# A transformer layer on eight cores: K instead of Q rides with the input, and the front of the kernel is put in another order

## The diff under test

The four K pieces travel with the input and are multiplied whole, and so is the first Q piece, which now has a transfer of its own. The other three Q pieces and the four P pieces are split in halves, each half with its own semaphore count. `dist` and `rate` have a transfer of their own, ahead of P; the rest of the tables comes behind P. On the engines the work on k goes ahead of that on q, the third P piece ahead of the scores, both sets of exponentials ahead of the copy of u, the attention ahead of the halo part of the pooling, and the mixing into the first output piece, between its second and its third block.

```diff
-PIECES = [("Q", j, 0, 2 * BANK) for j in range(4)]
-PIECES += [("K", j, 0, BANK) for j in range(4)]
+PIECES = [("K", j, 0, BANK) for j in range(4)]
+PIECES += [("Q", j, 0, 2 * BANK) for j in range(4)]
...
-WHOLE = {AT["Q", j, 0] for j in range(4)}
-HALVED = {AT["O", 1, 0], AT["O", 0, 0]}
-
-RING_START = 3
-FRONT_SLOT = [None] * LEADS + [(0, j * BANK) for j in range(4)] + [(1 + j // 2, j % 2 * 2 * BANK) for j in range(4)]
+WHOLE = {AT["K", j, 0] for j in range(4)} | {AT["Q", 0, 0]}
+HALVED = {AT["Q", j, 0] for j in range(1, 4)} | {AT["P", j, 0] for j in range(4)} | {AT["O", 1, 0], AT["O", 0, 0]}
+
+RING_START = 4
+FRONT_SLOT = [None] * LEADS + [(j // 2, j % 2 * 2 * BANK) for j in range(8)]
...
-T_DIST, T_RATE, T_HALO = 0, 2 * P, 3 * P
-T_MAP = T_HALO + GROUPS * HALO
+    return X_WORDS + BANK + (0 if j else N_COLS)
+
+
+E_DIST, E_RATE, EARLY_WORDS = 0, 2 * P, 3 * P
+T_HALO, T_MAP = 0, GROUPS * HALO
...
+def split_count(i, h=1):
+
+    parts = lambda j: 0 if j in WHOLE else 2 if j in HALVED else 1
+    return sum(parts(j) for j in range(i)) + (h + 1 if i in HALVED else parts(i))
...
-    return (AT["K", 3, 0], AT["P", 1, 0], AT["P", 3, 0])[n] if n < RING_START else i - slots
+    return LEADS + 2 * n + 1 if n < RING_START else i - slots
...
-            for i in range(LEADS, FRONT - 1):
+            for i in range(LEADS, FRONT):
+                if i == AT["P", 0, 0]:
+                    sp.dma_start(early, early_d).then_inc(early_in, 16)
                 load_piece(i)
             sp.dma_start(tables, tables_d).then_inc(tables_in, 16)
-            for i in range(FRONT - 1, FIRST_MLP):
+            for i in range(FRONT, FIRST_MLP):
...
-            inverse_root(q_var, q_r, 8, q_var_ready, q_r_ready)
             inverse_root(k_var, k_r, 4, k_var_ready, k_r_ready)
 
-            pool.wait_ge(tables_in, 16)
+            pool.wait_ge(early_in, 16)
             for g, w in enumerate(WINDOWS):
                 nc.gpsimd.tensor_scalar(out=band[:, g, :], in0=rate, scalar1=1.0 / w, scalar2=None,
                                         op0=ALU.max).then_inc(band_steps, 1)
+            inverse_root(q_var, q_r, 8, q_var_ready, q_r_ready)
...
-            high_part(4)
-            high_part(5)
-            high_part(6)
+            half_high(5, 0)
+            half_high(5, 1)
+            square_k()
+            half_high(6, 0)
+            half_high(6, 1)
+            half_high(7, 0)
+            half_high(7, 1)
+            halo_high()
+            scale_distances(0)
+            half_high(8, 0)
+            half_high(8, 1)
+            copy_values()
             square_q()
-            high_part(7)
-            halo_high()
-            high_part(8)
-            high_part(9)
-            high_part(10)
-            square_k()
-            copy_values()
-            scale_distances(0)
+            half_high(9, 0)
+            half_high(9, 1)
+            copy_kT()
+            half_high(10, 0)
+            half_high(10, 1)
+            half_high(11, 0)
+            half_high(11, 1)
             scale_distances(1)
             copy_qT()
-            high_part(11)
-            copy_kT()
             half_high(12, 0)
             exponentials(0)
+            exponentials(1)
             copy_u_own()
-            exponentials(1)
+            copy_pT(0)
             half_high(12, 1)
-            copy_pT(0)
+            copy_pT(1)
             copy_u_halo()
-            copy_pT(1)
             half_high(13, 0)
+            b_high()
             copy_pooled()
-            b_high()
             a_high()
             half_high(13, 1)
             high_part(14)
...
             def half_low(i, h):
-                dve.wait_ge(half_hi[i], h + 1)
-                words = slice(h * 2 * BANK, (h + 1) * 2 * BANK)
+                dve.wait_ge(w_hi, split_count(i, h))
+                words = slice(h * width(i) // 2, (h + 1) * width(i) // 2)
                 nc.vector.tensor_tensor(out=lo_of(i)[:, words], in0=raw_of(i)[:, words],
                                         in1=hi_of(i)[:, words].bitcast(F32),
-                                        op=ALU.subtract).then_inc(half_lo[i], 1)
+                                        op=ALU.subtract).then_inc(w_lo, 1)
 
...
+            gain_x(3)
             add_squares(2)
-            gain_x(3)
             x_low(3)
             add_squares(3)
             join_squares()
-            low_part(4)
-            low_part(5)
+            half_low(5, 0)
+            half_low(5, 1)
             input_variance()
+            half_low(6, 0)
+            half_low(6, 1)
+            key_sums()
+            half_low(7, 0)
+            half_low(7, 1)
+            halo_low()
+            half_low(8, 0)
+            half_low(8, 1)
+            key_norm()
             query_sums()
-            low_part(6)
-            low_part(7)
-            halo_low()
-            low_part(8)
+            half_low(9, 0)
+            half_low(9, 1)
+            half_low(10, 0)
+            half_low(10, 1)
             query_norm()
-            low_part(9)
-            low_part(10)
-            key_sums()
-            key_norm()
-            low_part(11)
+            half_low(11, 0)
+            half_low(11, 1)
             softmax_head(0)
             softmax_head(1)
+            half_low(12, 0)
             softmax_tail(0)
-            half_low(12, 0)
             softmax_tail(1)
             half_low(12, 1)
             half_low(13, 0)
...
             def project_kv(j):
 
                 i = AT["K", j, 0]
-                weights_ready(i)
-                pe.wait_ge(x_lo_ready, j + 1)
-                hi, lo = blocks(i, 2 * P)
+                landed(pe, i)
+                pe.wait_ge(x_gained, j + 1)
                 for n in range(2):
                     k = 2 * j + n
                     for c in range(2):
-                        out, tokens = bank[KV_B[c]][:, 0:2 * P], slice(c * CHUNK, c * CHUNK + P)
-                        last = passes(out, x_hi[:, k, tokens], x_lo[:, k, tokens], hi[:, n, :], lo[:, n, :],
-                                      k == 0, k == KT - 1)
+                        last = nc.tensor.matmul(bank[KV_B[c]][:, 0:2 * P], x_gain[:, k, c * CHUNK:c * CHUNK + P],
+                                                raw_of(i)[:, n * 2 * P:(n + 1) * 2 * P],
+                                                start=k == 0, stop=k == KT - 1)
                 last.then_inc(w_used, 1)
 
             def project_u(j):
                 i = AT["P", j, 0]
-                weights_ready(i)
                 hi, lo = blocks(i, BANK)
                 for n in range(2):
+                    weights_ready(i, n)
                     k = 2 * j + n
                     last = passes(bank[U_B], x_hi[:, k, own], x_lo[:, k, own], hi[:, n, :], lo[:, n, :], k == 0, k == KT - 1)
                 if j == 3:
...
 
             def project_q(j):
                 i = AT["Q", j, 0]
-                landed(pe, i)
-                pe.wait_ge(x_gained, j + 1)
+                if i in WHOLE:
+                    landed(pe, i)
+                    pe.wait_ge(x_gained, j + 1)
+                    for n in range(2):
+                        last = nc.tensor.matmul(bank[Q_B], x_gain[:, n, own], raw_of(i)[:, half_cols(n)],
+                                                start=n == 0, stop=False)
+                    last.then_inc(w_used, 1)
+                    return
+                pe.wait_ge(x_lo_ready, j + 1)
+                hi, lo = blocks(i, BANK)
                 for n in range(2):
+                    weights_ready(i, n)
                     k = 2 * j + n
-                    last = nc.tensor.matmul(bank[Q_B], x_gain[:, k, own], raw_of(i)[:, half_cols(n)],
-                                            start=k == 0, stop=k == KT - 1)
+                    last = passes(bank[Q_B], x_hi[:, k, own], x_lo[:, k, own], hi[:, n, :], lo[:, n, :],
+                                  False, k == KT - 1)
                 last.then_inc(w_used, 1)
 
             def transpose_k():
...
                 if (half, dh) == (1, 0):
                     pe.wait_ge(b_hi, 1)
                     for n in range(4):
+                        if n in between:
+                            between[n]()
                         if n % 2 == 0:
-                            pe.wait_ge(half_lo[i], n // 2 + 1)
+                            weights_ready(i, n // 2)
                         nc.tensor.matmul(bank[X1_B[dh]], abT_hi[:, 4 + n, :], hi[:, n, :], start=n == 0, stop=False)
                         nc.tensor.matmul(bank[X1_B[dh]], abT_hi[:, 4 + n, :], lo[:, n, :], start=False, stop=False)
                     pe.wait_ge(b_lo, 1)
...
                     if n in between:
                         between[n]()
                     if i in HALVED and n % 2 == 0:
-                        pe.wait_ge(half_lo[i], n // 2 + 1)
+                        weights_ready(i, n // 2)
                     k = 4 * half + n
```

(82 more changed lines are left out.)

## What the kernel has to compute

```python
h = rms_norm(x, norm1_g)
proj = h @ w_in                            # 1024 -> 512 (u) + 512 (q) + 128 (k) + 128 (v)
a = pool_mixer(u, pool_w, pool_scale)      # trailing means over 2, 4, 8, 16 tokens, then a 128x128 map per group
q, k = rms_norm(q, q_norm_g), rms_norm(k, k_norm_g)     # per head of 64
s = q @ k.T / 8 - slopes * dist            # own chunk of 64 tokens and the one before
p = softmax of s with a sink per head
b = p @ v
x = x + concat(a, b) @ w_out
h2 = rms_norm(x, norm2_g)
x = x + square(relu(h2 @ w_up)) @ w_down   # 1024 -> 4096 -> 1024
```

## Where the time went without the edit

| what | before |
|---|---|
| time, median of 3 runs | 152.37 us (152.03 to 153.14) |
| the profiled execution's own time | 152.4 us |
| its span, slowest core | 150.7 us |
| TensorE matmuls busy | 140.6 us (93%) |
| VectorE busy | 114.1 us (76%) |
| ScalarE busy | 108.5 us (72%) |
| DMA, mean over the span | 302 GB/s, 45.46 MB |
| TensorE's share of the chain that ended last | 78% |

### Profiler output for the unedited kernel

One profiled execution on the slowest core, in us unless ns is written; L12 is line 12 of the kernel. 1 busy time (PEld: TensorE's weight loads), 2 busy tenths in 40 slices (PEclk: granted clock), 3 DMA queues, 4 the chain that ended last, 5 costly groups with the idle time before them and its releaser, 6 DMA issues.

```text
span 150.7 us, 2193 instructions; the slowest of 8 cores (149.1 to 150.7 us)
## 1 busy us (share of the span) xinstructions
PE 140.6 (93%) x668; PEld 109.4 (73%) x668; DVE 114.1 (76%) x116; ACT 108.5 (72%) x134; POOL 14.2 (9%) x29
## 2 busy tenths in 40 slices
PE   5479999999899899999999999999999999999992
PEld 1033499777676677888888888888888888888892
DVE  0047689458568979999989959959959777974971
ACT  3053697849979997969998697697689669666700
POOL 6000060782000000400000000000000000000000
PEclk9978999999999999999999999999999999999999
DMA  3999999999999999999999999999999999987003
GB/s 92 228 309 292 340 356 327 346 348 325 347 348 344 346 331 348 354 330 333 294 322 311 335 335 357 341 339 333 359 339 346 348 333 348 338 251 233 24 14 125
DMA packets 8218, 45.46 MB, mean 302 GB/s; under 512 B 912, under 2 KB 1168, under 8 KB 4112
## 3 DMA queue, kind: packets, MB, share of 16 engines
q1 hardware_dynamic: 8208, 45.34, 90.1%
HBM read 44.81 MB, written 0.52 MB: 301 GB/s over the span
## 4 chain that ended last, share of the span: by engine, by line
PE 78%; DMA 7%; DVE 6%; ACT 4%; issue 3%; SPq 1%; DVEq 0%; ACTq 0%
PE bank L752 23%; PE bank L754 23%; PE bank L753 22%; DMA lead_s<-lead 7%; PE bank L936 2%; DVE low L537 2%; ACT high L357 1%; DVE s_max L623 1%; PE bank L789 1%; PE bank L788 1%; PE bank L823 1%; DVE x_gain L551 1%; PE bank L843 1%; PE bank L857 1%; ACT x_hi L369 1%
## 5 line engine op out<-in xcount | busy, mean ns | idle before, releaser
L537 DVE TENSOR_TENSOR low<-raw,high 128x2048 fp32r<-128x2048 f32 (+2 forms) x46 | 84.5, 1870 | 11.7 <-ACT high L357 11.5
L357 ACT ACTIVATE high<-raw 128x2048 fp32r<-128x2048 f32 (+2 forms) x46 | 70.9, 1577 | 5.7 <-DMA raw<-w 5.5
L752 PE MATMUL bank<-high,x1T_hi 128*128 128x512 f32 x64 | 25.9, 405 | 0.1
L752 PE MATMUL bank<-high,hT_hi 128*128 128x512 f32 (+1 forms) x68 | 25.7, 378 | 0.0
L754 PE MATMUL bank<-high,hT_lo 128*128 128x512 f32 (+1 forms) x68 | 25.6, 377 | 0.0
L753 PE MATMUL bank<-low,hT_hi 128*128 128x512 f32 (+1 forms) x68 | 25.6, 376 | 0.0
L754 PE MATMUL bank<-high,x1T_lo 128*128 128x512 f32 x64 | 25.0, 391 | 0.0
L753 PE MATMUL bank<-low,x1T_hi 128*128 128x512 f32 x64 | 24.9, 389 | 0.0
L752 PEld LDWEIGHTS bank<-high,hT_hi 128*128 128x128 f32 x68 | 12.8, 188 | 2.3
L753 PEld LDWEIGHTS bank<-low,hT_hi 128*128 128x128 f32 x68 | 12.8, 188 | 2.3
L754 PEld LDWEIGHTS bank<-high,hT_lo 128*128 128x128 f32 x68 | 12.8, 188 | 2.4
(11 more groups left out here) (117 smaller groups left out, 161.3 us busy)
## 6 DMA issues: line engine op xcount, KB each, us to landing
raw<-w SPq DMA_DIRECT2D x32, 1024.0 KB, 11.4
raw<-w SPq DMA_DIRECT2D x12, 512.0 KB, 9.9
lead_s<-lead SPq DMA_DIRECT2D x3, 704.0 KB, 10.6
raw<-w SPq DMA_DIRECT2D x4, 256.0 KB, 13.6
lead_s<-lead SPq DMA_DIRECT2D x1, 721.0 KB, 6.6
x_tok<-x SPq DMA_DIRECT2D x1, 512.0 KB, 26.4
tables_s<-tables SPq DMA_DIRECT2D x1, 480.0 KB, 16.6
y<-x SPq DMA_DIRECT2D x1, 256.0 KB, 2.1
```

Source lines behind the costliest of these rows:

```text
L357: nc.scalar.activation(hi_of(i), raw_of(i), ACT.Copy).then_inc(w_hi, 1)
L537: nc.vector.tensor_tensor(out=lo_of(i), in0=raw_of(i), in1=hi_of(i).bitcast(F32), op=ALU.subtract).then_inc(w_lo, 1)
L752: nc.tensor.matmul(out, a_hi, b_hi, start=first, stop=False)
```

## On the chip

Run time went up by 3.0%.

The changed kernel is slower. Its two undisturbed executions took 157.65 and 156.43 us, the kernel before took 152.23 us (median of 4), and the ratio is 1.030 with a 95% interval of 1.021 to 1.040.

What follows compares the result with a forecast made beforehand. TensorE's chain from scores through mixing to its restart on the third output piece was to bound the kernel. Scores 1.0 us earlier, then 13.3 instead of 11.0 us, gave plus 1.2 us, 0.8 taken: 153.1 us, range 151.0 to 154.8.

Steps and rivals of the forecast that it cites:

- the front: TensorE's work ahead of the scores: smaller transfers and less unsplit Q should end the scores near 31.0 rather than 32.0 us.
- The first P matmul: Start of P on TensorE, ahead of the scores: at 24.68 us before, it should come near 22.
- a wait for the norm of q: Ahead of the scores, the query norm sits behind more VectorE splits (0.69 us each): put at 0.8 us of waiting.
- the prediction's own terms, 2.7 less 1.4 less 0.8: Ahead of the scores: earlier first P matmul, less third P piece (1.4 us), less query norm wait (0.8 us).
- The stretch behind the scores: From the scores' end to the mixing's end: counted 13.3 us instead of 11.0, the mixing ending near 44.2 instead of 43.0.
- The moved P piece: Third P piece, put ahead of the scores on TensorE: takes 1.4 us out of the stretch behind them.
- The halo pooling behind the attention and the mixing inside the output piece: Additions behind the scores: halo pooling (1.0 us) behind the attention and four output matmuls (0.9 us) before the mixing.
- The order of the exponentials, the copy of u and the output split: Behind the scores: VectorE half split (1.2 us) before the first softmax tail; both exponentials before the copy pooling needs, unsized.
- The restart 6.6 us behind the mixing: TensorE goes on with the third output piece 6.6 us behind the mixing; what follows the mixing is the same in both.
- Taking only 0.8 of the counted 1.2 us: Whole kernel: counted plus 1.2 us, took 0.8 of it, as TensorE and the splits may overlap better than counted.

## Review

### Why the prediction was wrong

The prediction said 153.1 us, with 151.0 to 154.8. The time was 156.4 to 157.7 us, 3.0% slower than before.

- **Main cause.** There are two. The new order of work makes every core slower even at full clock, by some 2.8 us (median span 152.8 us against 150.0): the scores end 1.0 us later in the mean of the cores, and from the end of the scores to the end of the mixing it takes 13.1 us where it took 11.3. And the pauses that this order leaves on TensorE are followed by a fall of its clock to 1.2 GHz on most cores. One fall lengthens the stretch to 14.3 to 14.7 us, two to 16.1 us, and the slowest of eight cores sets the time. With the third P piece and the whole order of before put back from the scores on, the stretch was 11.1 us, the cores at full clock spanned 150.4 us and the kernel took 153.6 us in its one usable execution. With twelve extra matmuls in the pause behind the scores and nothing else changed, 14 of 16 undisturbed cores (mean clock 0.97 or more) were at 0.996 or more instead of 14 of 34, and their median span fell from 153.9 to 152.5 us.
- **The step that failed: the clock, which was not in the sum.** The prediction counted a longer stretch, but gave no term to what a TensorE that idles for some 2 us in it does behind that: here its clock fell. On the changed kernel's undisturbed cores the median span was 152.8 us with a mean clock of 0.996 or more (14 cores), 154.3 us at about 0.989 (15) and 155.8 us at about 0.978 (5): 1.5 us for each step. In the kernel before, 14 of 50 undisturbed cores were at 0.989 as well, but at a median span only 0.5 us above those at full clock (150.3 against 149.9 us). On the one profiled core of that kind the fall lay at 8 to 14 us, in the whole Q pieces, and not between the scores and the mixing. And putting the P piece back alone moved the fall instead of removing it: no profiled core fell behind the scores then, but four of eight ahead of them, where TensorE waited for the norm of q and the copy of its transpose; 15 of 28 undisturbed cores were still under 0.996.
- **The second step that failed: the front.** It was to bring the scores 1.0 us earlier, and they came 1.0 us later in the mean of the eight cores (31.9 against 30.9 us; on the slowest cores 32.3 against 32.0). The first P matmul did come near 22 us as forecast (22.26 us, 24.68 before). But of these 2.4 us on the slowest cores the P piece that was moved ahead took 1.4 and a wait for the norm of q took 1.1 (up to 1.4 on other cores), where 0.8 had been put down; and the prediction's own terms, 2.7 less 1.4 less 0.8, gave only 0.5 and not the 1.0 that it used. The chain on core 0 of the changed kernel shows the wait (start us, us, what):

```profile
8.25 16.73 DMA raw<-w
...
25.22 2.17 ACT high L367 x4
...
27.60 0.69 DVE q_n L627
...
28.53 0.63 PE bank L835 x4
```

  The norm of q stands on VectorE behind the split of the third P piece, so it waits for that piece's transfer, which lands at 24.98 us, and for its copies on ScalarE. TensorE had started 2.4 us earlier and stood still before the transposes of q. Core 0's VectorE timeline has the two halves of that split right ahead of the norm:

```profile
25.93 1.74 DVE L552 TENSOR_TENSOR low<-raw,high 128x512 fp32r<-128x512 f32 x2 [0.82 <-ACT high L367]
27.60 0.68 DVE L627 TENSOR_TENSOR q_n<-bank,q_r 128x512 f32<-128x512 f32 x1
```

  With the third P piece and the order of before put back from the scores on, what is left of the change cost about 0.5 us on cores at full clock (150.4 against 149.9 us), so the front was no gain at all. The P piece alone, put back, brought the scores 0.7 us earlier and not 1.4, since it had also covered the copy of the transposed q.
- **The stretch behind the scores: right in direction, its size right by luck.** It was to grow from 11.0 to 13.3 us, and at full clock it grew from 11.3 to 13.1 us. But two errors cancelled. The moved P piece was to take 1.4 us out of it and took nothing: with that move alone in the kernel before the stretch stayed at 11.2 us, TensorE's idle time before the transposes grew from 0.3 to 1.7 us instead, and with the P piece alone put back in the changed kernel it stayed at 13.1 us. The softmax on the other engines sets the length there, not TensorE's work: in either order the first transposes start only when VectorE's scores let them. The additions were counted too high in return. The halo pooling behind the attention and the mixing inside the output piece were put at 1.9 us and are 1.3 us: with them alone put back the stretch was 11.8 us. The order of the exponentials, the copy of u and the output split were put at 1.8 us, 1.2 for the split and 0.6 that the sum needs but the prediction doesn't name, and are 0.7 us: with them alone put back it was 12.4 us.
- **What the moved P piece did in the order of before** is shown by that move alone: scores 1.3 to 1.5 us later, half of the undisturbed cores with a lowered mean clock instead of 14 of 50, and 155.2 us for the kernel in its one usable execution.
- **The restart 6.6 us behind the mixing** held: 48.37 to 55.00 us. From there on the loss was carried to the end undiminished, 5.4 us at the mixing and 5.4 us in the span.
- **Taking only 0.8 of the counted 1.2 us**, for overlap that might be better than counted, went the wrong way: the cores at full clock lost about 2.8 us. Even without any clock fall the kernel would have come to about 155.0 us (an estimate: the 152.2 us of before and these 2.8 us), just past the range's upper end of 154.8; the falls added the rest.

### What to carry to other kernels

When work of TensorE is moved ahead of a step that other engines have to finish (here the softmax), ask what will fill TensorE while they do. Taking the work out of that wait doesn't shorten the wait; the work costs its length ahead of the step, and the pause it leaves can be followed, on some cores, by a slower clock. With eight cores the slowest sets the time, so a clock fall that hits one core in two is paid nearly every time. A split or a norm in a fixed order waits for all that is ahead of it, including a transfer that it doesn't need.

### What the runs showed of the hardware

- The same program, with nearly the same pause, kept its clock on one core and lost it on another in one execution: from 34 to 38 us core 0 was busy for 1.66 us and stayed at 1.00, core 4 for 1.66 us and fell to 0.60. The Trainium skill's page "TensorE: Matmul & The Clock Gate", section "What's actually happening", says that the moments at which the chip looks at the activity run freely and aren't tied to the kernel's start. The spread over cores here agrees with it, but no run here shows those moments.
- How often the clock fell behind the pause in the softmax went with its length. On one chip it was six of eight profiled cores with a pause of 2.2 us (mixing and pooling put back) and two of eight with 1.5 us (softmax order put back). In the other profiled executions it was five of eight with 2.2 us (the changed kernel), three of eight with 1.5 to 1.8 us (the P piece moved in the kernel before), none of eight with 0.8 us or less (the P piece put back), and none of six with the pause filled. These are single executions, and what TensorE did around the pause differs a little between them.
- Two chips differed by about as much as the effects here: the kernel before took 152.35 to 152.84 us on one and 153.93 to 156.04 us on the other.
